# Attention with the next half block's scores inside the values of this one, and the sample's index scores behind tile 0

## The edit

Four things change.

1. *Order within the attention.* `events` and `ahead` are gone. Every tile now walks its eight halves in one way: PE issues the first pair's and second pair's units of half 0, and from then on the units of half i+1 inside the values of half i: behind each turn of transposes (one for each 128-key block) it issues `per` units, `per` being the units of the next half over the key blocks of this one, rounded up (1, but more in the first halves of tile 0 and where a block has few keys). `steps` also says behind which of ACT's copies each of the next half's four exps stands. DVE issues, for each half: the inverse of its four row sums, the masks of half i+1, the product of half i-1 (each half now has its own, of two head pairs), and then the convolution taps. The inverse sums are spread as one more turn of each half (four products) through the transposes' banks.
2. *Room.* The two halves of a block have probabilities of their own in the arena: halves of even and of odd number never share. For that `H`, `ROPE`, `PLEIN`, `CARS` and the page table move into the arena behind what was its end, and some loads by POOL wait for the heads of the tile before they write there.
3. *The sample.* Its index scores, its 31 taps and its normalisation stand behind tile 0's heads instead of ahead of them, with its four index buffers elsewhere in the arena.
4. *Convolution and plan.* In tile 0 PE does two channel groups instead of four; DVE does the taps all inside the halves, 6, 5, 5, 5, 5, 5 (`CONV_FILLS`). The variance of tiles 1 and 2 stands inside the output projection, which now does the attention's half of the first four output groups ahead of the convolution's half. The budgets of `room` are larger in up, down and gate and zero ahead of the attention (`pre`).

Line numbers said of after are those of the changed kernel. First PE, ACT and the layout:

```diff
-PROB_N = 8704
-PE_CONV = {0: 4, 1: 0, 2: 0, 3: 0, 4: 0}
-PRE_TAPS = 7
+PE_CONV = {0: 2, 1: 0, 2: 0, 3: 0, 4: 0}
+CONV_FILLS = ((0, 6), (6, 11), (11, 16), (16, 21), (21, 26), (26, 31))
...
+def steps(nk, nxt):
+    if nxt is None:
+        return 1, []
+    blk, jj = nxt
+    per = -(-2 * blk.nch // nk)
+    exps = []
+    for x in range(2):
+        last = ((x + 1) * blk.nch - 1) // per
+        exps += [(min(last + 2 + m, nk - 1), 2 * jj + x, m) for m in range(2)]
+    return per, exps
...
     if kind == "pre":
-        return (60000, 99) if g == 0 else (12000, 0)
+        return (60000, 99) if g == 0 else (0, 0)
     if kind == "score":
-        return 5500, 4
+        return 5500, 0
...
-            at = AF0 if j < 2 else AF0 + (PROB_N - 4 * blk.e if blk.g else 4 * TILE)
-            return view(at + (j % 2) * 2 * blk.e, [2, blk.e])
+            at = AF0 + (j // 2) * 4 * TILE * (blk.g + 1) + (j % 2) * 2 * blk.e
+            return view(at, [2, blk.e])
...
+            def unit(blk, j, c):
+                w = blk.widths[c]
+                bank = unit_bank("scores", blk.score0 + j * blk.nch + c)
+                for m in range(2):
+                    r = slice(64 * m, 64 * m + 64)
...
+                ins.then_inc(a_full, 1)
...
+                todo = []
+                if i < 7:
+                    nxt, jn = units[i + 1]
+                    todo = [(nxt, 2 * jn + x, c) for x in range(2) for c in range(nxt.nch)]
+                per, _ = steps(nk, units[i + 1] if i < 7 else None)
...
+                    if kc == nk:
+                        pe.wait_ge(sum_full, half + 1)
+                        for x in range(4):
...
+                for kc in range(nk):
+                    turn(kc + 1)
+                    for what in todo[per * kc:per * kc + per]:
+                        unit(*what)
                     pe.wait_ge(t_copied, k0 + kc + 1)
                     for kv in range(2):
-                        ins = mm(PP[2][64 * kv:64 * kv + 64, jj * 2 * P:(jj + 1) * 2 * P],
-                                 V[:, kc, 64 * kv:64 * kv + 64], PT[:, (k0 + kc) % 2, kv * 2 * P:(kv + 1) * 2 * P],
-                                 start=kc == 0, stop=kc == blk.nk - 1)
+                        ins = mm(PP[2 + jj][64 * kv:64 * kv + 64, 0:2 * P],
+                                 V[:, kc, 64 * kv:64 * kv + 64], PT[:, (p0 + kc) % 2, kv * 2 * P:(kv + 1) * 2 * P],
+                                 start=kc == 0, stop=kc == nk - 1)
                     ins.then_inc(t_used, 1)
...
+                units = halves(t.mine)
+                blk = t.mine[0]
+                for j in range(2):
+                    for c in range(blk.nch):
+                        unit(blk, j, c)
+                if t.g:
+                    final_norm(tiles[t.g - 1])
+                for i in range(8):
+                    values(t, units, i)
+                    if i == 6:
+                        pe.wait_ge(t_copied, t.mine[3].turn0 + t.mine[3].nk + 1)
                         conv_mean(t)
-                    elif kind == "variance":
-                        sum_squares(t, "mean512", PP[3], 4)
+                if t.g in (0, 3):
+                    pe.wait_ge(t_copied, t.mine[3].turns)
+                    conv_variance(t)
...
+                pe.wait_ge(o_used, 8 * (t.g + 1))
+                if t.wide:
+                    pe.wait_ge(so_full, 8)
+                w = [weight_pair(), None]
+                for i in range(4):
...
+                    if i == 3 and t.g == 0:
+                        pe.wait_ge(std_a, 6)
+                    part(i, w[i // 2], 0, 4)
+                    if i == 0 and t.g in (1, 2):
+                        conv_variance(t)
+                pe.wait_ge(cs_full, 4 * (t.c + 1))
...
+                for i in range(4):
+                    part(i, w[i // 2], 4, KT_D)
+                if after is not None:
+                    sum_squares(after, "ones", NRM, KT_D)
+                for p in range(2, OUT_PAIRS):
...
+                if t.g == 0:
+                    sample_index()
...
+                    A.copy(PT[:, p % 2, :], PP[k % 2][:, :]).then_inc(t_copied, 1)
+                    for at, j, m in exps:
+                        if at == kc:
+                            exp(units[i + 1][0], j, m)
...
+                units = halves(t.mine)
+                for m in range(2):
+                    exp(t.mine[0], 0, m)
+                if t.g:
+                    final_norm(tiles[t.g - 1])
+                for m in range(2):
+                    exp(t.mine[0], 1, m)
+                for i in range(8):
+                    values(units, i)
+                conv_variance(t)
+                conv_swish(t)
```

DVE's side, and its main program:

```diff
+            def masks(units, i):
+                blk, jj = units[i]
+                if jj == 0:
...
+                if i >= 2:
+                    before, jb = units[i - 2]
+                    ve.wait_ge(t_full, before.turn0 + (jb + 1) * (before.nk + 1))
...
+                for j in (2 * jj, 2 * jj + 1):
...
+                    masked(blk, j)
+                    selection(("score", blk.b, j, 0))
...
+            def invert(blk, jj):
+                half = 2 * blk.b + jj
+                ve.wait_ge(e_full, 4 * blk.b + 2 * jj + 2)
+                if half >= 2:
+                    old, jo = blocks[blk.b - 1], jj
+                    ve.wait_ge(t_full, old.turn0 + (jo + 1) * (old.nk + 1))
+                W.reciprocal(RINV[:, half % 2, 0:4], RSUM[:, blk.b % 2, 4 * jj:4 * jj + 4]).then_inc(sum_full, 1)
...
+            def finish(blk, jj):
+                ve.wait_ge(t_copied, blk.turn0 + (jj + 1) * (blk.nk + 1))
+                ve.wait_ge(t_used, blk.pv0 + (jj + 1) * blk.nk)
+                cols = slice(jj * 2 * P, (jj + 1) * 2 * P)
+                W.tensor_tensor(tiles[blk.g].heads_out(blk.rows)[:, 2 * jj:2 * jj + 2, :],
+                                PP[2 + jj][:, 0:2 * P].rearrange("p (j q) -> p j q", j=2),
+                                T3[:, cols].rearrange("p (j q) -> p j q", j=2), ALU.mult).then_inc(o_used, 1)
...
+                units = halves(t.mine)
+                masks(units, 0)
+                if t.g:
+                    final_norm(tiles[t.g - 1])
+                for i in range(8):
+                    blk, jj = units[i]
+                    invert(blk, jj)
+                    if i < 7:
+                        masks(units, i + 1)
+                    if i:
+                        finish(*units[i - 1])
+                    selection(("value", blk.b, jj, 0))
+                    if i < len(CONV_FILLS):
+                        conv_taps(t, *CONV_FILLS[i])
+                conv_centre(t)
+                finish(*units[7])
+                conv_scale(t)
...
-            conv_taps(sample, 0, CONV_W)
             selection(("pre", 0, 0, 0))
-            conv_taps(tiles[0], 0, PRE_TAPS)
```

More of the change, by code:

```diff
@@ L124, in make_blocks, with halves @@
         blk.score0 = 4 * sum(x.nch for x in blocks[:b])
[L125 to L150 removed]
+        blk.pv0 = 2 * sum(x.nk for x in blocks[:b])
+        blk.turn0 = 2 * sum(x.nk + 1 for x in blocks[:b])
+        blk.turns = blk.turn0 + 2 * (blk.nk + 1)
+    return blocks
+def halves(mine):
+    return [(blk, jj) for blk in mine for jj in range(2)]
+def steps(nk, nxt):
[8 more added lines that the diff above has]
+    return per, exps
 def slots(g, mine):
@@ L163, in slots @@
     out.append(("pre", g, 0, 0))
-    for kind, blk, jj in events(mine):
-        if kind == "scores":
+    units = halves(mine)
+    for n in range(-1, 8):
+        if n < 7:
+            blk, jj = units[n + 1]
             if jj == 0:
@@ L168, in slots @@
             out += [("score", blk.b, 2 * jj, 0), ("score", blk.b, 2 * jj + 1, 0)]
-        elif kind == "values":
-            out.append(("value", blk.b, jj, 0))
+        if n >= 0:
+            out.append(("value", units[n][0].b, units[n][1], 0))
     return out
@@ L238, in make_plan @@
         assert not queue
+        for slot in slots(g, mine):
+            if slot[0] in ("due", "score", "value"):
+                assert all(step[0] != "index" for step in plan[slot])
     return plan
@@ L780, in _ @@
                     last = t.mine[-1]
-                    sp.wait_ge(t_full, last.turn0 + 2 * last.nk)
+                    sp.wait_ge(t_full, last.turns)
                     load_x1(tiles[g + 1])
@@ new lines, in weight_pair, with part @@
+                def weight_pair():
+                    return RING[:, weights(), :].rearrange("p (m k n) -> p m k n", m=2, k=KT_D)
+                def part(i, w, first, last):
+                    if t.wide and first == 0:
+                        slot_free(t, ("O", i, 0), h_add, 24 * t.g + i + 1)
+                    for k in range(first, last):
+                        ins = product(t, t.o_bank(i), w[:, i % 2, k, :], t.xc(k), k == 0, k == KT_D - 1)
+                    if last == KT_D:
+                        ins.then_inc(mm_done, 1)
```

301 lines of the change are left out of this document (105 added, 196 removed).

## What the kernel has to compute

```python
q, k, v, qi, ki, wi, glu = project(rmsnorm(h, g_mix), ...)      # one input projection
# sparse attention: 8 heads of 64, 2 groups of keys and values
score = einsum('bths,bth->bts', relu(einsum('bthd,bsd->bths', qi, ki)), wi)
score = where(causal, score, NEG);  _, sel = top_k(score, 256)  # per query, the 256 best keys
s = where(sel_valid, q @ k[sel] * HEAD_DIM ** -0.5, NEG)
a = softmax(s) @ v[sel]
# convolution branch: 512 channels, 31 taps, causal
c = silu(layernorm(causal_dwconv(glu, state, w_dw, b_dw)))
h = h + concat([a, c]) @ w_out
# gated feed-forward (2816 wide, with a convolution of width 3), then an input embedding
h = h + (silu(u1) * u2) @ w_down
h = h + (p @ w_ple) * sigmoid(rmsnorm(h) @ w_ple_gate)
y = rmsnorm(h, g_final)
```

## The kernel as it stood

| | |
|---|---|
| Time, median of 3 runs | 4782.57 us (4781.78 to 4788.23) |
| Profiled execution, its own time | 4783.0 us |
| its span (first to last instruction) | 4781.5 us |
| mean granted PE clock | 0.939 of full |
| PE busy | 4216.5 us (88%) |
| DVE busy | 2532.0 us (53%) |
| ACT busy | 1135.9 us (24%) |
| POOL busy | 419.8 us (9%) |

### Its profile

One profiled execution on the slowest core, in us unless ns is written; L12 is line 12 of the kernel. 1 busy time (PEld: TensorE's weight loads), 2 busy tenths in 40 slices (PEclk: granted clock), 3 DMA queues, 4 the chain that ended last, 5 costly groups with the idle time before them and its releaser, 6 DMA issues. The chain is left out here.

```text
span 4781.5 us, 43055 instructions
## 1 busy us (share of the span) xinstructions
PE 4216.5 (88%) x13688; PEld 2142.2 (45%) x13688; DVE 2532.0 (53%) x4743; ACT 1135.9 (24%) x2307; POOL 419.8 (9%) x842
## 2 busy tenths in 40 slices
PE   7996698999977999999967899999956769999997
PEld 3641344444433344443433344444422326777775
DVE  2370358788347138787765237787689521231312
ACT  1132311212114212222034212212123443120211
POOL 3322000444420000000000000000000000000000
PEclk9898899999988999999989999999977889999998
DMA  4314012344420111121110111122110037111221
GB/s 137 113 42 111 27 62 71 123 135 131 136 94 34 62 53 71 66 71 68 68 63 1 53 53 71 62 75 71 57 53 1 1 102 212 56 68 66 71 75 41
DMA packets 157585, 349.74 MB, mean 73 GB/s; under 512 B 21441, under 2 KB 103873, under 8 KB 135777
## 3 DMA queue, kind: packets, MB, share of 16 engines
q1 hardware_dynamic: 124112, 274.74, 17.1%
q0 software_dynamic: 33296, 72.68, 5.1%
HBM read 334.33 MB, written 55.16 MB: 81 GB/s over the span
## 5 line engine op out<-in xcount | busy, mean ns | idle before, releaser
L970 PE MATMUL ps<-arena,weight_ring 128*128 128x512 f32 x3936 | 1725.0, 598 | 30.1 <-DVE arena L1822 15.4
L970 PEld LDWEIGHTS ps<-arena,weight_ring 128*128 128x128 f32 x3936 | 750.9, 192 | 990.8 <-issue 972.1
L1961 DVE TENSOR_SCALAR_CACHE_REDUCE t_t<-arena,threshold_tried 128x384 bf16<-128x384 f32 (+13 forms) x448 | 661.8, 1477 | 10.9 <-DVE arena L1932 0.2
L968 PE MATMUL ps<-arena,weight_ring 128*128 128x288 f32 x2592 | 638.8, 409 | 16.5 <-DVE arena L1822 11.1
L968 PEld LDWEIGHTS ps<-arena,weight_ring 128*128 128x128 f32 x2592 | 496.6, 192 | 156.1 <-issue 12.8
L983 PE MATMUL ps<-arena,weight_ring 128*128 128x512 f32 (+1 forms) x1360 | 523.6, 548 | 1.3 <-DMA weight_ring<-in_w_pairs 1.3
L2194 DVE SCALAR_TENSOR_TENSOR arena<-arena,ffn_conv_w 128x512 f32<-128x512 f32 x352 | 264.2, 751 | 428.8 <-ACT ffn_carry L1746 245.2
L983 PEld LDWEIGHTS ps<-arena,weight_ring 128*128 128x128 f32 x1360 | 253.2, 206 | 264.1 <-issue 262.1
L1131 PE MATMUL ps<-arena 64*128 64x512 f32 (+3 forms) x640 | 176.1, 665 | 160.2 <-DVE neg_max L2081 159.7
L1730 ACT COPY arena<-ffn_carry 128x2 f32<-128x2 f32 x176 | 33.8, 192 | 1178.9 <-PE ps L970 815.9
L1156 PE MATMUL ps<-const_mats,arena 128*128 128x128 f32 x1088 | 206.0, 326 | 99.8 <-ACT arena L1608 84.9
(11 more groups left out here) (228 smaller groups left out, 3644.0 us busy)
## 6 DMA issues: line engine op xcount, KB each, us to landing
weight_ring<-in_w_pairs SPq DMA_DIRECT2D x165, 1024.0 KB, 4.8
weight_ring<-in_w_down SPq DMA_DIRECT2D x64, 704.0 KB, 4.0
gathered_k<-in_k_t POOLq DMA_DIRECT2D x256, 64.0 KB, 2.0
gathered_v<-in_v_t POOLq DMA_DIRECT2D x256, 64.0 KB, 2.1
arena<-gathered_k SPq DMA_DIRECT2D x64, 256.0 KB, 5.4
arena<-gathered_v SPq DMA_DIRECT2D x64, 256.0 KB, 3.3
arena<-in_x_t SPq DMA_DIRECT2D x8, 1024.0 KB, 6.9
gathered_idx<-in_idx_t POOLq DMA_DIRECT2D x256, 32.0 KB, 1.9
```

Source lines behind the costliest of these rows:

```text
L968: ins = mm(bank[:, half, :], w, src[:, half, :], start=start, stop=stop)
L970: ins = mm(bank, w, src, start=start, stop=stop)
L1961: step(W.tensor_scalar(junk, S, TRY[:, :].bitcast(F32), 0.0, ALU.is_ge, ALU.add, accum_out=COUNT[:, :]))
```

## On the chip

Change in run time: -4.0%.

The changed kernel takes 4592.76 us (median of 4 runs, 4590.66 to 4596.42), the kernel before 4782.17 beside it: ratio 0.9603, interval [0.9586, 0.962], -190 us. The profiled execution took 4594.13, its span is 4592.6. The forecast was 4633, that is -150. The sign, the range and the order of the stages hold; each of the three later tiles gained 12 to 17 us more than its term said, and tile 0 gained 9 less.

What follows compares the result with a forecast made beforehand. PE and DVE taking turns in the attention stretches were taken to bound the kernel. Terms -71 (tile 0 and sample), +12, -26 and -65 (tiles 1 to 3) sum to -150 on 4783.0: 4633 us, range 4550 to 4730.

Steps and rivals of the forecast that it cites:

- each of the three later tiles: Terms for tiles 1, 2 and 3 against the kernel before: +12, -26 and -65 us.
- tile 0: Tile 0 with the sample: half the convolution off PE, output projection begins at 501 against 572, -71 us.
- The mechanism in the heads: Attention halves: PE two units ahead, stands 2 to 6 us behind DVE's taps in tiles 1 and 2, then low clock.
- M: Masks of a half at PE's pace, n units: 6.5 us in tile 1, 10.8 in tile 2, 15.8 in tile 3.
- The product: DVE's product with the inverses in each half of the heads, charged 0.7 us.
- the burst: Index stage: GpSimd's stores and tables behind its gathers delay pages; 6 us kept, bounds 0 and 14.
- Rival A: Heads of tiles 1 to 3: masks cost only DVE's own busy time, PE's clock does not fall; 4552 us, chance 0.23.
- Rival B: Heads of tiles 1 to 3: exps at full length between copy and product, 92 us more; 4725 us, chance 0.13.
- Rival C: Heads of all tiles: PE's clock stays at its low level, together 240 us; 4873 us, chance 0.06.
- Rival D: Only the change's first part acts; tile 0 alone would give 4712 us; no chance of its own.
- Nothing in the feed-forward stages: Feed-forward stages keep their work and get no new waits; only 35 us of tries come in on DVE.

Runs made afterwards that it cites:

- e7: Changed kernel without 20 of the 31 convolution taps in tiles 2 and 3 (second to fifth half); convolution result not computed: 4558.69 us, ratio 0.9533.
- e4: Changed kernel with unread products where PE stands, 20 (tile 1) or 10 (tile 2) in six halves each: 4580.43 us, ratio 0.9579.
- e1: Changed kernel with the next half's units back behind this half's values, ACT's exps likewise behind the last copy: 4656.36 us, ratio 0.974.
- e6: Changed kernel with all four channel groups of tile 0's convolution on PE again: 4607.68 us, ratio 0.9633.
- e8: Changed kernel with GpSimd's rope load and its stores of tile 0 and the sample moved behind the 28th index unit: 4581.21 us, ratio 0.9579.
- e9: e8 with ACT's four swishes of tile 0 moved from ahead of its first copy to ahead of the ninth index relu: 4571.05 us, ratio 0.9556.
- e3: Changed kernel with all units of the next half in a row behind the second turn, ACT's exps moving with them: 4628.78 us, ratio 0.9682.
- e2: Changed kernel with twice as many units behind each turn (per doubled), ACT's exps moving with them: 4577.43 us, ratio 0.9572.
- e5: Kernel before with only the convolution's split: PE does two channel groups in tile 0 instead of four: 4783.6 us, ratio 1.0005.
- e11: e10 with unread products where PE stands, 10 in six halves of tile 1 and 4 in four of tile 2: 4545.31 us, ratio 0.9503.
- e10: Changed kernel with e9 and e2 together, and in tile 0 all units in a row as in e3: 4552.51 us, ratio 0.9517.

## Review

### Why the prediction was right, and which terms were off

- *The mechanism in the heads* held: PE two units ahead, about one stop a half, behind DVE's taps, low clock behind most of them. The stops were longer than the 2 to 6 us forecast: 6.2 to 9.3 in tile 1, 3.4 to 6.7 in tile 2. Shown by the half above, and by e7 (tile 2: taps are the path), e4 (the clock) and e1 (the place of the units). In tile 3 PE and DVE nearly meet, as it said; e7 shows that PE has the little more to do.
- *The term that was mis-sized* is M, "1.4 + (n - 2) turns + 1.2". It counts a turn too many. The third unit has its turn already behind it when DVE frees its bank, so from there to the last unit it is n - 3 turns, and then the last unit's own time and its mask. For the half shown (n 6): 1.3, three turns of 2.05 and 1.8 for the clock (2418.95 to 2426.89), 1.57: 10.9, against 13.3 charged. 1.35 of the 2.4 are the turn less the unit's own 0.7, 0.7 the clock, 0.3 the mask of the last unit, only 256 keys wide. The first half of tile 1, with n 4 and hardly a stop (0.55 us, third unit at the high level; its second and fourth units are 128 keys wide), shows it without the clock: 4.74 us, where the formula gives 6.5. Over the seven masks of tile 1 (50.8 us, charged 63) and of tile 2 (84.5, charged 93) that is 12 and 9 us; in tile 3 the last five take 75.0, charged with their clock about 84. The product costs 0.33, not 0.7, another 2 us a tile. The rest of the 17, 14 and 12, 1 to 3 us each, lies mostly in the tails.
- *Tile 0*: convolution and heads as forecast, and e6, worked out in the same way, has its output projection 1 us from the expected place. A wait without a term is PE's for the inverses (L2151), 13.5 us in five halves of tile 0. The index stage was 12 us longer: 6 for ACT's copy, which the sum left out although the diff shows swish ahead of `sample_index` on ACT, and 6 for the burst, charged 6 with bounds 0 and 14, measured 12.4. e8 and e9 take both away.
- *Rival A* (DVE not held to PE's pace, 4552) was half right by the number and wrong in kind: masks still take 7 to 9 us in six of tile 1's seven halves, where DVE's own work is 5.3, and a stop remains in nearly every half. Its own sign, tile 1 shorter by over 10 us, did not come: 9 shorter with the variance moved out of it, 5 with the variance counted. By e3 (and in tiles 1 and 3 nearly by e2), DVE's own pace is reached when units are packed, and in e3 PE's turns and ACT's copies are then late.
- *Rival B* (exps, 92 us): the copies cost PE 20.6 us in all (58.8 before), exps at a half's start 0.4 to 2.3, and 3.9 to 15.4 at the start of a tile. What it describes is seen in e3, where the copies cost 76.5. *Rival C* (low clock): the clock rose in tiles 1 to 3 (0.82, 0.85, 0.79 to 0.83, 0.89, 0.88); in tile 0's heads it fell to 0.71, just over the 0.7 named as its sign. *Rival D*: excluded by the table of stages, where tiles 1 to 3 all got shorter, and by e1.
- *Nothing in the feed-forward stages*: 3360.2 against 3365.3 with the variance. DVE took the tries there: in tile 2's rest it is busy 562.6 us instead of 529.6. The waits for the up-projection's rows grew by 1 us, from 16.5 to 17.4.
- *The chances*: the prediction says that C is most of the 0.17 outside its range, but it gave C 0.06.

### What to carry to other kernels

When two engines alternate over banks, write one period out, event by event, with the bank's release as the start, before multiplying it by a count: a formula off by one turn was here most of 30 us over 19 halves. Packing score units closer has a best value: two a turn was 15 us better than one, all in a row 36 us worse, and the exps that moved with them then held up the copies. And a piece of work taken off an engine (e5) is worth nothing until something else that is ready can move into its place.

### What the runs showed that I had not expected

- Many short stops left the clock alone. In the middle halves of tiles 2 and 3, in the changed kernel, e2 and e4, units behind a stop of 3.4 us or more ran at the low level, but for one behind 4.29 us that began at the high level and fell to the low one 0.5 us later; behind stops of 1.0 to 3.1 us they ran at the high one. Two of the changed kernel, PE at a unit of 512 keys:

```profile
2495.07 2.08 PE L1136 MATMUL ps<-arena 64*128 64x512 f32 x4 [3.42 <-DVE neg_max L2118]
...
3577.15 1.13 PE L1136 MATMUL ps<-arena 64*128 64x512 f32 x4 [1.34 <-DVE neg_max L2118]
```

  The first took 2.08 us (1.2 GHz), the second 1.13 (2.4 GHz). The length of the stop alone does not decide it. In e11 a stop of 2.38 us, behind unread products in tile 1, was followed by the low level:

```profile
1373.77 2.08 PE L1137 MATMUL ps<-arena 64*128 64x512 f32 x4 [2.38 <-DVE neg_max L2125]
```

  The prediction had charged 2.5 us for each of six halves and for the tail of tiles 1 and 2, whatever the stop.
- Filling such stops with unread products pays 7 us in e11 over e10 (4545.3 against 4552.5; the intervals of the ratios, [0.949, 0.9516] and [0.9504, 0.953], still touch, but the slowest of e11's five runs, 4546.6, is faster than the fastest of e10's, 4550.3). In e4's tile 1, where they outlasted the stop, six halves gained 2.7 us in all.
